# Postponing GpSimd's convolution sums, skipping one attention slot, and reordering the opening of a macaron block on eight cores

## The edit

The convolution's two sums on GpSimd become a step of their own, "cp". Up to two of them wait in a list, `sums`; they are put behind the next late vector part that is put behind a finished rotation or other step, and a third pushes the oldest out; before "ls" all are put down. A slot is not placed right behind a rotation after which a late vector part has just been put. In the opening, the projections of weight 6 for tile 0 move from before the halo's projections to behind the root of tile 1's norm, the squares of tile 1 begin one projection earlier, and the first weight is asked for when the first quarter of tile 0's input has come instead of the last.

```diff
--- before.py
+++ after.py
@@ -241,12 +241,11 @@
             self.pj.release(s, e)
             if cc == 1:
                 self.a1[l].take(s)
-            if cc:
-                ev("a1", s)
-                self.tmp.take(s)
-                self.tmp.release(s, ev("a2", s))
-            else:
-                self.a2[l].take(s)
+            (self.tmp if cc else self.a2[l]).take(s)
+        elif kind == "cp":
+            k = ("cv",) + s[1:]
+            ev("a1", k)
+            self.tmp.release(k, ev("a2", k))
         elif kind == "ls":
 
             self.scb.take(s); self.ptb.take(s); self.pvb.take(s)
@@ -441,7 +440,8 @@
 def with_units(g, line):
 
 
-    st, k, credit, pace, have, late, turns = [], 0, 0.0, None, [], [], 0
+
+    st, k, credit, pace, have, late, sums, turns = [], 0, 0.0, None, [], [], [], 0
 
     def slot():
         nonlocal k
@@ -450,8 +450,15 @@
         k += 1
 
     def settle():
-        st.extend(late)
+        st.extend(late + (sums if late else []))
+        if late:
+            sums.clear()
         late.clear()
+
+    def add_up():
+        settle()
+        st.extend(sums)
+        sums.clear()
 
     for x in line:
         if x[0] == "pace":
@@ -471,15 +478,20 @@
         if x[0] == "ls":
 
             assert k < 4 or k % 2 == 0
-            settle()
+            add_up()
         st.append(x)
         have.append(x)
         turns += {"kq": 1, "rr": -1}.get(x[0], 0)
+        fresh = bool(late) and x[0] == "rr"
         if turns == 0:
             settle()
+        if x[0] == "cv" and x[2]:
+            if len(sums) == 2:
+                st.append(sums.pop(0))
+            sums.append(("cp",) + x[1:])
         credit += cost(x)
 
-        if pace and turns == 0 and credit >= (pace if k <= NU else 1.7) and k < NU + 4 and (k >= NU or needs(g, k) in have[:-2]):
+        if pace and turns == 0 and credit >= (pace if k <= NU else 1.7) and not fresh and k < NU + 4 and (k >= NU or needs(g, k) in have[:-2]):
             slot()
             credit = min(credit - pace, pace / 2)
     while k < NU + 4:
@@ -503,7 +515,7 @@
         st += squares(0, 0, c)
     st += norm("n1", 0, 0)
     n1h, n11 = norm("n1", 0, "h"), norm("n1", 0, 1, 4)
-    for fc in range(NW):
+    for fc in range(NW - 1):
         add(("gu", 0, 0, fc, 0))
         if 2 <= fc < 5:
             for c in range(4 * (fc - 2), min(4 * (fc - 1), 10)):
@@ -511,15 +523,15 @@
         if fc == 4:
             st += n1h[:1]
         if fc == 5:
-            st += n1h[1:]
-    st += squares(0, 1, 0) + squares(0, 1, 1) + squares(0, 1, 2) + squares(0, 1, 3)
+            st += n1h[1:] + squares(0, 1, 0) + squares(0, 1, 1)
     for fc in range(NW):
         add(("gu", 0, 0, fc, "h"))
-        if fc < 3:
-            st += squares(0, 1, 2 * fc + 4) + squares(0, 1, 2 * fc + 5)
-        if fc == 2:
-            st += n11[:1]
-        if fc > 2:
+        if fc < 4:
+            st += squares(0, 1, 2 * fc + 2) + squares(0, 1, 2 * fc + 3)
+        if fc == 3:
+
+            st += n11[:1] + [("gu", 0, 0, NW - 1, 0)] + n11[1:2]
+        if fc > 3:
             st += n11[fc - 2:fc - 1]
     st += [("gu", 0, 0, fc, 1) for fc in range(NW)]
     for g in range(NG):
@@ -1267,11 +1279,14 @@
                 for n in P.load_at.get(i, ()):
                     block, g = P.wkey[n]
                     width, src = w_ap(block)
+                    if n == 1:
+                        E.wait_ge("x03", 16)
                     if n >= NW:
                         E.wait_ge(*P.wmm[n - NW])
                     nc.gpsimd.dma_start(out=wt[n % NW][:, 0:width], in_=src).then_inc(*done(f"wl{n % NW}", n, 16))
 
-            E.wait_ge("x03", 16)
+
+            E.wait_ge("x00", 16)
             for i, s in enumerate(steps):
                 kind = s[0]
                 cast_loads(i)
@@ -1306,20 +1321,20 @@
                     E.wait_ge("r1", at["r1", s])
                     E.wait_ge("r2", at["r2", s])
                     tt(out=out, in0=t1, in1=t2, op=ALU.add).then_inc(*done("rp", s))
-                elif kind == "cv":
+                elif kind == "cp":
                     g, cc, l = s[1:]
-                    if cc:
-                        y = cvo[:, cc, l * NT:l * NT + NT]
-                        E.wait_ge("cv", at["cv", s])
-                        if cc == 1:
-                            free(P.a1[l], s)
-                            tt(out=a1[l][:], in0=cvo[:, 0, l * NT:l * NT + NT], in1=y, op=ALU.add).then_inc(*done("a1", s))
-                        else:
-                            E.wait_ge("a1", at["a1", ("cv", g, cc - 1, l)])
-                            tt(out=a1[l][:], in0=a1[l][:], in1=y, op=ALU.add).then_inc(*done("a1", s))
-                            E.wait_ge("a2", at["a2", ("cv", g, cc - 1, l)])
-                        E.wait_ge("cs", at["cs", s])
-                        tt(out=a2[l][:], in0=a2[l][:], in1=tmp[P.tmp.slot[s]][:], op=ALU.add).then_inc(*done("a2", s))
+                    k = ("cv",) + s[1:]
+                    y = cvo[:, cc, l * NT:l * NT + NT]
+                    E.wait_ge("cv", at["cv", k])
+                    if cc == 1:
+                        free(P.a1[l], k)
+                        tt(out=a1[l][:], in0=cvo[:, 0, l * NT:l * NT + NT], in1=y, op=ALU.add).then_inc(*done("a1", k))
+                    else:
+                        E.wait_ge("a1", at["a1", ("cv", g, cc - 1, l)])
+                        tt(out=a1[l][:], in0=a1[l][:], in1=y, op=ALU.add).then_inc(*done("a1", k))
+                        E.wait_ge("a2", at["a2", ("cv", g, cc - 1, l)])
+                    E.wait_ge("cs", at["cs", k])
+                    tt(out=a2[l][:], in0=a2[l][:], in1=tmp[P.tmp.slot[k]][:], op=ALU.add).then_inc(*done("a2", k))
                 elif kind == "at":
                     g, k = s[1:]
                     if k < NU:
```

## The program it belongs to

```python
x = x + 0.5 * swiglu(rmsnorm(x, ffn1_norm), w_gate1, w_up1, w_down1)      # x: 2 x 8192 x 1024, D_FF 2816
h = rmsnorm(x, mix_norm)
glu_a, glu_b, q, k, v, g_conv, g_attn = split(h @ w_in)
u = causal_depthwise_conv(glu_a * sigmoid(glu_b), dw_w, dw_b)              # width 31
conv_out = silu(layernorm(u, ln_g, ln_b)) @ conv_w_proj                    # over the 1024 channels
attn_out = sliding_window_gqa_sinks(rope(q), rope(k), v, sinks) @ attn_w_o # 16 heads, 4 kv heads, window 128
x = x + (sigmoid(g_conv + b) * conv_out + sigmoid(g_attn + b) * attn_out) @ w_out
x = x + 0.5 * swiglu(rmsnorm(x, ffn2_norm), w_gate2, w_up2, w_down2)
return rmsnorm(x, final_norm)
```

## Baseline

| | |
|---|---|
| median of three runs | 1673.27 us (1673.06 to 1674.11) |
| the profiled execution | 1672.81 us, span of its slowest core 1671.4 us |
| cores | 1667.8 to 1671.4 us, granted clock 0.991 to 0.994 |
| TensorE matmul busy | 1590.6 us, 95% of the span |
| VectorE, ScalarE, GpSimd busy | 637.3 (38%), 565.6 (34%), 506.4 us (30%) |
| chain that ended last | TensorE 85%, VectorE 6%, issue 4%, ScalarE 3%, DMA 1%, GpSimd 1% |

### Its profile

The page is one execution under the profiler, slowest core; times in us unless marked ns, Lnnn a source line. Parts: engine busy times, 40 slices in busy tenths (PEclk is TensorE's granted clock), DMA queues, the critical chain, the costliest instruction groups (busy, mean ns, idle before and its releaser), DMA issues.

```text
span 1671.4 us, 26727 instructions; the slowest of 8 cores (1667.8 to 1671.4 us)
## 1 busy us (share of the span) xinstructions
PE 1590.6 (95%) x8945; PEld 746.3 (45%) x9108; DVE 637.3 (38%) x1113; ACT 565.6 (34%) x1283; POOL 506.4 (30%) x645
## 2 busy tenths in 40 slices
PE   5899999899899999999999999999989999999997
PEld 2445555444344444444444444444434444444444
DVE  2342212555457633221334421154445864311114
ACT  2322112356565633111222211135556573311112
POOL 1000023346635543000330001334663554300032
PEclk9999999999999999999999999999999999999999
DMA  8454232597776777654459433359777677754343
GB/s 161 98 92 70 44 61 47 95 183 156 146 126 115 124 121 113 122 110 78 70 84 208 79 64 52 65 101 180 154 146 125 103 128 123 113 91 73 53 69 110
DMA packets 77203, 177.83 MB, mean 106 GB/s; under 512 B 9872, under 2 KB 32656, under 8 KB 77072
## 3 DMA queue, kind: packets, MB, share of 16 engines
q0 software_dynamic: 41616, 135.48, 49.8%
q1 hardware_dynamic: 34768, 39.55, 8.9%
q10 hardware_dynamic: 688, 1.09, 0.3%
HBM read 298.70 MB, written 12.85 MB: 186 GB/s over the span
## 4 chain that ended last, share of the span: by engine, by line
PE 85%; DVE 6%; issue 4%; ACT 3%; DMA 1%; POOL 1%; DVEq 0%; ACTq 0%; SPq 0%; POOLq 0%
PE pj L780 53%; PE pj L823 18%; PE pj L935 4%; PE pj L862 3%; PE pj L944 2%; DVE xn L1121 1%; PE pv_ps L898 1%; PE sc_ps L916 1%; ACT S L1053 1%; PE pt_ps L881 1%; DMA wt<-wall 1%; DVE TM L1222 1%; DMA XS<-xt 1%; DVE z L1213 1%; DVE X L1118 1%
## 5 line engine op out<-in xcount | busy, mean ns | idle before, releaser
L780 PE MATMUL pj<-xn,wt 128*128 128x512 bf16 (+1 forms) x4553 | 944.2, 364 | 24.6 <-DVE xn L1121 9.3
L780 PEld LDWEIGHTS pj<-xn,wt 128*128 128x128 bf16 x4656 | 433.0, 98 | 522.0 <-issue 56.2
L823 PE MATMUL pj<-H,wt 128*128 128x512 bf16 (+2 forms) x1598 | 315.2, 356 | 1.6
L1128 DVE TENSOR_TENSOR H<-tmp,pj 128x512 bf16<-128x512 f32 (+1 forms) x198 | 127.2, 642 | 462.8 <-PE pj L780 421.3
L1272 POOL DMA_DIRECT2D wt<-wall x206 | 114.3, 556 | 508.4 <-PE pj L780 434.2
L983 ACT ACTIVATE tmp<-pj 128x512 f32<-128x512 f32 (+1 forms) x198 | 110.7, 561 | 461.8 <-PE pj L780 461.6
L823 PEld LDWEIGHTS pj<-H,wt 128*128 128x128 bf16 x1628 | 151.8, 98 | 163.2 <-issue 2.3
L1289 POOL TENSOR_TENSOR acc<-acc,tmp 128x512 f32<-128x512 f32 (+1 forms) x85 | 107.4, 1264 | 209.5 <-ACT tmp L994 204.7
L994 ACT ACTIVATE tmp<-X 128x512 f32<-128x512 f32 (+1 forms) x86 | 53.2, 619 | 255.8 <-DVE X L1140 255.8
L1053 ACT ACTIVATE S<-S,sm 128x129 f32<-128x129 f32 x256 | 99.6, 394 | 49.6 <-DVE sm L1244 49.4
L1339 POOL TENSOR_TENSOR P<-S,sm 128x512 bf16<-128x512 f32 x64 | 66.9, 1046 | 119.5 <-DVE sm L1249 93.8
(11 more groups left out here) (134 smaller groups left out, 1172.5 us busy)
## 6 DMA issues: line engine op xcount, KB each, us to landing
wt<-wall POOLq DMA_DIRECT2D x206, 512.0 KB, 6.6
wt<-wd POOLq DMA_DIRECT2D x64, 352.0 KB, 4.4
RR<-ush SPq DMA_DIRECT2D x128, 135.0 KB, 5.9
XS<-xt SPq DMA_DIRECT2D x14, 512.0 KB, 7.5
outT<-X SPq DMA_DIRECT2D x24, 256.0 KB, 5.8
ush<-uT SPq DMA_DIRECT2D x32, 128.0 KB, 4.6
wt<-w POOLq DMA_DIRECT2D x16, 256.0 KB, 5.1
outT<-X SPq DMA_DIRECT2D x16, 128.0 KB, 2.3
```

Source lines behind the costliest of these rows:

```text
L780: i = mm(out[:, 0:n], lhsT=w[:, kc, sub * 128:sub * 128 + 128], rhs=xn[:, kc, c0:c0 + n], start=kc == 0, stop=kc == 7)
L823: i = mm(ps_pj(s)[:, 0:n], lhsT=d_view(block, g)[:, j, :], rhs=H[:, fc, c0:c0 + n], start=fc == 0, stop=fc == NFC - 1)
L1128: tt(out=H[:, fc, c0:c0 + n], in0=tmp[P.tmp.slot[s]][:, 0:n], in1=ps_pj(s + ("u",))[:, 0:n], op=ALU.mult).then_inc(*done("h", s))
```

## Timing with the edit

About level: a run takes 0.36% more time than it did.

The changed kernel takes 1680.17 us (median), the kernel before 1673.36 us in the same comparison; the ratio is 1.0036, with a 95% interval of 1.0021 to 1.0051. It is slower by about 6 us, where 9 us of gain were forecast. A few executions of either kernel ran in a disturbed state; the ratios here leave them out, so a median can differ a little from what its ratio says.

A forecast was written before the change was run, and what follows sets the result against it. TensorE was taken to bound the kernel, leaving only gaps between its matmuls to win. The terms 5 + 3.4 - 3 + 3 + 1 = 9.4 us gave 1673.3 - 9.4 = 1663.9 us, range 1659 to 1669.5 us.

The forecast's parts named there:

- TensorE is the bound, and only its gaps can be won: Whole kernel: TensorE is busy 95% of the span at full granted clock; only gaps between its matmuls can be won back.
- The rotation sum ends 2.5 us sooner, 5 us in all: Mixer, score matmul waiting for GpSimd's rotation sum: postponing convolution sums saves about 2.5 us per group, 5 us back.
- No slot behind a late vector part, 3.4 us: Mixer, attention slot waiting 1.71 us for masked probabilities: moved one convolution later, it gives 2 x 1.7 = 3.4 us back.
- Postponed sums cost 1.5 us per group, at the layer norm: Mixer, layer norm's column sums needing the last two pairs of postponed sums: a charge of 1.5 us per group, 3 us.
- The moved pair of projections fills a gap in the opening, 3 us: Opening, 57.6 to 70 us: 16 projection matmuls, 3.5 us, fill the wait for the second tile's root; 3 us counted.
- The early first weight, 1 us: Opening: asked for earlier, the weight fills a DMA pause, but first projections need the normalised tile anyway; 1 us counted.
- The forecast's strongest case against itself: Layer norm waits 5 us in both groups, early weight delays first tile 2 us; only postponed rotation gained, about 1674 us.

## Looking back

### Why the forecast was wrong

**The main cause.** The change was forecast to save 9 us and instead cost 6 us. The cause is that postponing GpSimd's convolution sums holds the temporary buffers that those sums read. The squares of the convolutions share one ring of eight buffers with the rotations. With the sums put behind two rotations, the ring comes round to a buffer that still awaits its sum: VectorE idles 4.85 us before a rotation, and TensorE behind it 4.54 us, once in each of the two groups; a second round, before the layer norm, costs 2.08 us each. Together 2 x (4.54 + 2.08) = 13.2 us of new waits. GpSimd had time: the late sum's input was ready 10 us before GpSimd took up that convolution's sums, and GpSimd was idle for 4.52 us of them. The sum was late by its place in the list. One more buffer, with nothing else changed, brought the changed kernel from 1.0036 to 1.0004 of the kernel before; the same buffer in the kernel before brought nothing (0.9997). With the old opening put back the changed kernel still took 1.0034, so the loss is the mixer's. The forecast followed engines and never asked how long a buffer is held.

Point by point:

- *TensorE is the bound, and only its gaps can be won.* Right as to the bound, not quite as to the gaps. Its clock moves too: on the slowest core of the kernel before, a convolution 1 us behind a wait of 1.71 us took 3.47 us, with a granted clock of 0.72 over those 6 us, where it takes 1.91 us in stretches at 1.00. The sum of the forecast has no such term.
- *The rotation sum ends 2.5 us sooner, 5 us in all.* The mechanism was right, the size wrong in one group. The score matmul's wait fell from 2.78 to 0.34 us in the second group but only from 2.62 to 1.53 in the first, where another postponed pair of sums ran ahead of the rotation: 3.5 us.
- *No slot behind a late vector part, 3.4 us.* Right in size, and that in part by luck. With this rule alone the kernel took 0.9976 (0.9965 to 0.9987) of the time before, 4 us less. The waits of 1.71 us fell to 0.23 and nothing, but 1.13 and 1.42 us came back behind ScalarE's copies, which the forecast left out; net 0.6 us. A higher granted clock in the second group gave some 1.4 us more (an estimate from 0.96 against 0.92 over 30 us), and about 2 us are not located.
- *Postponed sums cost 1.5 us per group, at the layer norm.* This is the step that failed. The price stands at the rotations, 6.6 us per group, and its way is the buffer and not the data. The layer norm itself waited for nothing. Against the rule on slots alone, the mixer's two parts together are slower by 1.0034 / 0.9976, some 0.58% or 9.7 us, give or take 2.7. The main waits give 13.2 - 3.5 = 9.7 us; that the two agree so closely is chance, as smaller terms are left out (2.55 us of waits behind ScalarE's copies that are gone again, 0.5 us more in a third wait of the convolution, the clock). Postponing was not run without the rule, so this is a difference of two runs.
- *The moved pair of projections fills a gap in the opening, 3 us.* Wrong. The new order alone took 1.0008 (0.9998 to 1.0018). The pair did cut the wait behind the second tile's root, from 2.66 to 0.42 us. But where it came from it had covered the root and normalisation of the halo tile; there TensorE now waits 1.79 us. On one core the granted clock stood at 0.50 in the 6 us that followed, on three others at 0.60 to 0.72, on four at 1.00. The forecast looked only at the gap that is filled and not at the one that is opened.
- *The early first weight, 1 us.* Not seen. The forecast held that the first projections need the normalised tile anyway, by a wait of 5.6 us; that was the slowest core's. On the other seven, the wait at the same place was for the weight, 3.4 to 6.1 us. With the weight asked for early and nothing else changed, a wait of 2.4 to 2.9 us for the normalised tile stood there on seven cores, yet the halo's first column sum started no sooner (32.6 against 31.95 us as a mean over the cores). TensorE's waits for tile 0's squares were 11.5 us as a mean, against 10.8 us before; but kernels with the late weight show up to 11.1 us and one with the early weight 11.0, so it isn't shown that the early load slows tile 0. Its effect on the whole time stayed unresolved.

The forecast's strongest case against itself named the pile of sums, but put it at the layer norm and at 1674 us.

Here is the buffer's trace in two lines, one of VectorE and one of TensorE, as the changed kernel shows them:

```profile
452.97 0.69 DVE L1193 SCALAR_TENSOR_TENSOR tmp<-pj,cosb 128x512 f32<-128x512 f32 x1 [4.85 <-POOL acc L1337]
454.02 3.33 PE L874 MATMUL pj<-RR,wt 128*32 128x512 bf16 x32 [4.54 <-DVE tmp L1193]
```

The first line's operation reads `pj` and `cosb`; GpSimd's `acc` is neither. A releaser that wrote none of the operands points to a wait for a buffer to come free, not for data; here the ninth buffer, which removed the wait, confirms it. VectorE also had other work ready: in the second group, the transposes whose masking follows at 1251.37 us had been done since 1239.7 us. The Trainium skill's "Perfetto Trace Analysis", in its section "Tensor Engine Instruction (MATMUL, LD_WEIGHTS)", says that ScalarE, VectorE and GpSimd work strictly first in, first out. The trace agrees: nothing passed the held rotation for 4.85 us.

### What to carry to other kernels

Postponing a consumer lengthens the hold on every buffer it reads. Before doing it, count along the list how many takers of that ring stand between the old place and the new one; if the count reaches the ring's size, an engine that has nothing to do with the postponed work can stop, and others behind it. A single late buffer is enough for that, even while the engine that does the postponed work has idle time.

Work that is moved into a gap leaves one. Read what the moved work covered at its old place (a root, a table load, a normalisation) with the same care as the gap it goes to.

A change in several parts is best timed in parts: here a part worth 4 us was hidden under one that cost 10.

### What the runs showed of the hardware

- A short wait can cost more than itself, and not on every core. With the new order of the opening alone, TensorE waits 1.79 us on seven cores and 1.51 on the eighth. Core 4 was busy 4.12 of 6 us between 44 and 50 us, and in the next 6 us the granted clock was 0.50, the lower of the two levels, 1.2 of 2.4 GHz, though TensorE was busy throughout. But four other cores of the same execution, busy 3.91 or 3.92 of the 6 us, stayed at 1.00. So the wait alone doesn't settle whether the clock falls. The kernel before stayed at 1.00 between 44 and 56 us on every core and fell later (0.77 on core 0 between 62 and 68 us). The Trainium skill's "TensorE: Matmul & The Clock Gate", Part 1, gives a half rate of 1.2 GHz as the gated state; the 0.50 here agrees.
- The table loads of ScalarE around each root in the opening took 1.28 us each, two per root, and stand in the path of the normalisation. The Trainium skill's "ScalarE: Activation LUTs", under "What ACT_TABLE_LOAD costs", has about 1283 ns for the load, which the trace confirms.
- One core is a poor witness of an opening. On the slowest core the halo's first column sum came 2.5 us sooner in the changed kernel (31.3 against 33.8 us), yet the mean over the eight cores was 32.3 against 31.95 us, later if anything.
